# DeltaNet square sums of queries and keys on two column halves of TensorE, logarithms written to both row halves

### Which function is being tuned?

```python
def l2norm(x):
    xf = x.astype(jnp.float32)
    return xf * lax.rsqrt(jnp.sum(xf * xf, axis=-1, keepdims=True) + L2_EPS)

def gdn_mixer(x, S0, conv_buf, chunk, w_in, conv_w, A_log, dt_bias, norm_w, w_out):
...
    qkv, new_buf = causal_short_conv(qkv, conv_buf, conv_w)
    q, k, v = jnp.split(qkv, [GDN_HEADS * GDN_DK, 2 * GDN_HEADS * GDN_DK], axis=-1)
    q = l2norm(q.reshape(B, T, GDN_HEADS, GDN_DK)) * GDN_DK ** -0.5
    k = l2norm(k.reshape(B, T, GDN_HEADS, GDN_DK))
...
    o, S = gated_delta_chunked(q, k, v, log_a, beta, S0.astype(jnp.float32), chunk)
```

### Which lines change?

The six square-sum units (three column ranges of 363 for the queries, three for the keys) become four units of 272 columns. In each, the first 64 columns of the ones matrix multiply the squared queries into output rows 0 to 63, and the other 64 multiply the squared keys into rows 64 to 127 of the same bank. Each unit is preceded by the `alone()` no-operation. ScalarE takes four logarithms a unit: of the query rows into both row halves of the query tile, and of the key rows into both row halves of the key tile. A head has 16 units instead of 18, and the places in the stream that hang on this count move with it.

```diff
--- before.py
+++ after.py
@@ -1376,12 +1376,11 @@
 
 UNIT = KD
 E_Q, E_K, E_V = [[(3 * j + m + 1) * UNIT for m in range(3)] for j in range(3)]
-E_SQ = [E_V[2] + 2 * UNIT + m + 1 for m in range(3)]
-E_SK = [E_SQ[2] + m + 1 for m in range(3)]
-E_Z = [E_V[2] + UNIT, E_V[2] + 2 * UNIT, E_SK[2] + UNIT]
-U_Z, U_SQ, U_SK = (9, 10, 17), 11, 14
-UNITS_A_HEAD = 18
-TILE_END = (3, 6, 9, 18)
+E_S = [E_V[2] + 2 * UNIT + m + 1 for m in range(4)]
+E_Z = [E_V[2] + UNIT, E_V[2] + 2 * UNIT, E_S[3] + UNIT]
+U_Z, U_S = (9, 10, 15), 11
+UNITS_A_HEAD = 16
+TILE_END = (3, 6, 9, 16)
 
 FILL = {"p1": 6, "p2": 5, "P": 2, "Y": 2, "sP": 1, "sY": 1, "s1": 1, "s2": 1, "kS": 2, "u": 1, "dS": 2,
         "kss": 2, "u2": 2, "o2": 2, "o2s": 2, "oss": 0, ("P", 0): 6}
@@ -1564,6 +1563,9 @@
     def unit_acc(u, m):
 
         return c.ps[:, 512 * (PJ + u % 2):512 * (PJ + u % 2) + CH[m][1]]
+
+    def sum_acc(u):
+        return bank(c, PJ + u % 2)[:, 0:SUB]
 
 
     conv_rows = c.work[:, 0:QKV]
@@ -1821,11 +1823,16 @@
                                 mm.then_inc(made, 1)
                             yield
 
-                def square_sums(n, j, u, peeled):
-                    pe.wait_ge(sqd, n * 2 + j + 1)
-                    for m, (o, cnt) in enumerate(CH):
+                def square_sums(n, u, peeled):
+                    pe.wait_ge(sqd, n * 2 + 2)
+                    for m in range(4):
+                        o, cnt = m * SUB, SUB
                         bank_free(n, u + m, peeled)
-                        pe.matmul(unit_acc(u + m, m), const(c, "ones"), rq[j][:, o:o + cnt], start=True, stop=True).then_inc(made, 1)
+                        alone()
+                        for j in range(2):
+                            r = slice(j * 2 * C, (j + 1) * 2 * C)
+                            mm = pe.matmul(sum_acc(u + m)[r, :], const(c, "ones")[:, r], rq[j][:, o:o + cnt], start=True, stop=True)
+                        mm.then_inc(made, 1)
                         yield
 
                 def stream(n, peeled):
@@ -1833,8 +1840,7 @@
                     for j in range(3):
                         yield from tile_products(n, j, [(m, 3 * j + m) for m in range(3)], peeled)
                     yield from tile_products(n, 3, [(m, U_Z[m]) for m in range(2)], peeled)
-                    yield from square_sums(n, 0, U_SQ, peeled)
-                    yield from square_sums(n, 1, U_SK, peeled)
+                    yield from square_sums(n, U_S, peeled)
                     yield from tile_products(n, 3, [(2, U_Z[2])], peeled)
 
                 def out_ahead():
@@ -2169,15 +2175,19 @@
                     act.wait_ge(taken, n * UNITS_A_HEAD + UNITS_A_HEAD)
                     act.activation(zT, nxt[3], ACT.Silu).then_inc(vz, 1)
 
-                def log(n, j, m):
-                    u = (U_SQ, U_SK)[j] + m
+                def logs(n, m):
+                    u = U_S + m
                     act.wait_ge(made, n * UNITS_A_HEAD + u + 1)
-                    o, cnt = CH[m]
-                    act.activation(rq[j][:, o:o + cnt], unit_acc(u, m), ACT.Ln, bias=const(c, "eps_dk" if j == 0 else "eps"),
-                                   scale=float(P) if j == 0 else 1.0).then_inc(taken, 1)
+                    o, cnt = m * SUB, SUB
+                    for j in range(2):
+                        sums = sum_acc(u)[j * 2 * C:(j + 1) * 2 * C, :]
+                        for r in (slice(0, 2 * C), slice(2 * C, P)):
+                            ins = act.activation(rq[j][r, o:o + cnt], sums, ACT.Ln, bias=const(c, "eps_dk" if j == 0 else "eps")[r, :],
+                                                 scale=float(P) if j == 0 else 1.0)
+                    ins.then_inc(taken, 1)
 
                 def root(n, j):
-                    act.wait_ge(taken, n * UNITS_A_HEAD + (U_SQ, U_SK)[j] + 3)
+                    act.wait_ge(taken, n * UNITS_A_HEAD + U_S + 4)
                     act.activation(rq[j], rq[j], ACT.Exp, scale=-0.5).then_inc(rooted, 1)
 
                 def keep_ahead(j):
@@ -2197,7 +2207,7 @@
                     events += [(E_V[0] + 4, lambda: gate(i)), (E_V[0] + 6, lambda: silu(n, 0)), (E_V[1], lambda: silu(n, 1)),
                                (E_V[1] + 1, lambda: squares(n, 0, False)), (E_V[1] + 2, lambda: squares(n, 1, False)),
                                (fill_through("u", 5) + 1, lambda: values(n, False))]
-                    events += [(E[m], lambda j=j, m=m: log(n, j, m)) for j, E in ((0, E_SQ), (1, E_SK)) for m in range(3)]
+                    events += [(E_S[m], lambda m=m: logs(n, m)) for m in range(4)]
                     events += [(fill_through("u", 7) + 1, lambda: root(n, 1)), (fill_through("dS", 7) + 1, lambda: root(n, 0))]
                     if not more:
                         events = [(AHEAD_FROM + HK * (j + 1), lambda j=j: keep_ahead(j)) for j in range(2 * AHEAD)]
@@ -2296,9 +2306,8 @@
                 values(0, True)
                 for m in range(2):
                     take_unit(0, 3, m, True)
-                for j in range(2):
-                    for m in range(3):
-                        log(0, j, m)
+                for m in range(4):
+                    logs(0, m)
                 for j in (1, 0):
                     root(0, j)
                 take_unit(0, 3, 2, True)
```

### Where does the old version spend its time?

The page is one execution under the profiler, slowest core; times in us unless marked ns, Lnnn a source line. Parts: engine busy times, 40 slices in busy tenths (PEclk is TensorE's granted clock), DMA queues, the critical chain, the costliest instruction groups (busy, mean ns, idle before and its releaser), DMA issues. The chain is left out here.

```text
span 3693.0 us, 59187 instructions
## 1 busy us (share of the span) xinstructions
PE 3519.0 (95%) x23050; PEld 2660.0 (72%) x23050; DVE 2023.6 (55%) x3254; ACT 955.4 (26%) x2183; POOL 1558.6 (42%) x1575
## 2 busy tenths in 40 slices
PE   8999999988999999999999989998989999999999
PEld 5666666656778888788677666676668788887887
DVE  4454555553675555666611255556565655556666
ACT  3444444442111111100000045555521111111002
POOL 0111001112459999543411034434414499997432
PEclk9999999997999999999999999999989999999999
DMA  4111111123412211543312310000043222114522
GB/s 155 36 48 48 48 42 36 48 60 119 131 46 70 70 58 58 180 121 100 132 28 63 79 31 7 1 2 2 7 133 83 94 66 74 64 58 128 160 78 86
DMA packets 307944, 263.49 MB, mean 71 GB/s; under 512 B 30650, under 2 KB 283699, under 8 KB 305779
## 3 DMA queue, kind: packets, MB, share of 16 engines
q1 hardware_dynamic: 301988, 252.97, 22.3%
q0 software_dynamic: 2048, 5.25, 0.5%
q10 hardware_dynamic: 3650, 1.64, 0.2%
HBM read 212.81 MB, written 51.08 MB: 71 GB/s over the span
## 5 line engine op out<-in xcount | busy, mean ns | idle before, releaser
L1819 PE MATMUL ps<-xn,work 128*128 128x363 f32 (+1 forms) x1536 | 537.6, 478 | 0.1
L405 PE MATMUL ps<-work 128*128 128x272 f32 x1612 | 385.0, 395 | 16.9 <-PEq L1641 7.3
L405 PEld LDWEIGHTS ps<-work 128*128 128x128 f32 x1612 | 306.8, 191 | 84.7 <-issue 21.3
L972 PE MATMUL ps<-work 128*128 128x272 f32 x1360 | 367.2, 392 | 0.0
L972 PE MATMUL ps<-xT,work 128*128 128x272 f32 x1280 | 340.6, 394 | 9.1 <-POOL work L1275 9.1
L1819 PEld LDWEIGHTS ps<-xn,work 128*128 128x128 f32 x1536 | 267.0, 190 | 113.9 <-issue 4.3
L972 PE MATMUL ps<-xn,work 128*128 128x272 f32 x1280 | 319.8, 392 | 0.0
L3574 POOL TENSOR_SCALAR work<-work 128x640 f32<-128x640 f32 (+7 forms) x256 | 197.3, 780 | 289.0 <-DVE work L3484 288.9
L972 PEld LDWEIGHTS ps<-work 128*128 128x128 f32 x1360 | 258.4, 190 | 53.3
L704 POOL TENSOR_TENSOR xT<-xT,work 128x272 f32<-128x272 f32 x96 | 195.3, 2047 | 229.4 <-DVE work L555 146.4
L972 PEld LDWEIGHTS ps<-xT,work 128*128 128x128 f32 x1280 | 241.7, 190 | 65.6 <-POOL work L1275 16.8
(11 more groups left out here) (504 smaller groups left out, 6055.5 us busy)
## 6 DMA issues: line engine op xcount, KB each, us to landing
work<-in_ffn_w_in_dram SPq DMA_DIRECT2D x160, 256.0 KB, 3.2
xn<-in_ffn_w_out_dram SPq DMA_DIRECT2D x46, 704.0 KB, 4.7
work<-in_gdn_w_in_dram SPq DMA_DIRECT2D x32, 512.0 KB, 4.0
work<-in_ffn_w_out_dram SPq DMA_DIRECT2D x18, 704.0 KB, 4.6
work<-in_gdn_w_out_dram SPq DMA_DIRECT2D x44, 256.0 KB, 3.5
ffn_parked_hidden_late<-work SPq DMA_DIRECT2D x20, 544.0 KB, 2.9
work<-ffn_parked_hidden_late SPq DMA_DIRECT2D x2, 5440.0 KB, 23.3
ffn_parked_residual<-xT SPq DMA_DIRECT2D x2, 4352.0 KB, 12.8
```

The lines of the kernel that those rows point to most:

```text
L405: mm = pe.matmul(acc(n, a), w[:, k, :], t[:, k, :], start=(first and k == 0), stop=(k == hk - 1), skip_group_check=True)
L972: ins = pe.matmul(acc(a, n), w[:, k, :], t[:, k, :], start=(first and k == 0), stop=(k == 1), skip_group_check=True)
L1819: mm = pe.matmul(unit_acc(u, m), w[j % 2][:, k, :], c.xn[:, k, o:o + cnt], start=(k == 0), stop=(k == KD - 1))
```

### How long did it take before?

| | |
|---|---|
| time, median of 3 runs | 3681.47 us (3680.85 to 3686.03) |
| profiled execution's own time | 3694.68 us |
| its span | 3693.0 us |
| PE (TensorE products) busy | 3519.0 us, 95%, x23050 |
| PEld (TensorE weight loads) busy | 2660.0 us, 72% |
| DVE (VectorE) busy | 2023.6 us, 55% |
| ACT (ScalarE) busy | 955.4 us, 26%, x2183 |
| POOL (GpSimd) busy | 1558.6 us, 42% |
| granted TensorE clock, mean | 0.981 of full speed |

### What did the forecast say?

The prediction took the kernel to be bound by TensorE's in-order stream, waiting for small ScalarE copies. Plus 2.7 us in each of seven pipelined heads (19 us) and 3 us in the first made 22 us: 3703 us, range 3691 to 3712.

### What happened to the run time?

New time over old: 1.0111, so slower.

The changed kernel takes 3726.62 us (3723.22 to 3735.89, 4 runs) against 3683.68 us (3680.85 to 3686.03, 4 runs): a ratio of 1.0111, 95% interval 1.0092 to 1.0131. It is slower by 43 us, where 22 were forecast.

The account below looks back on a forecast made before the run.

Parts of the forecast that it names:

- the right side: Whole launch: slower given 0.85, same 0.10, faster 0.05; 22 us of added time predicted.
- the price of a logarithm: ScalarE's square-sum logarithms: each 64x272 one estimated at 0.38 to 0.45 us, twelve for three units 4.6 to 5.4 us.
- the sum: Whole launch: plus 2.7 us in each of seven pipelined heads, 19 us, and plus 3 us in the first: 22 us.
- Waits were counted as time lost: TensorE's stream in a pipelined head: waits move the product of 600.06 to about 602.3 to 603.1, 2.6 us a head.
- The guess that half the rows save nothing: ScalarE's 64-row logarithms: halving the rows was guessed to save no time, within the 0.38 to 0.45 us estimate.
- The first head: First head, where nothing hides the logarithms: 16 times 0.42 less 6 times 0.56, plus 3 us.
- The mechanism: State recurrence: sixteen logarithms replacing six delay the u copy from 599.19 to 601.6 to 602.4 and hold TensorE's banks.
- TensorE's gain: Square sums: six products about 3.7 us a head, four pairs 2 to 2.8 us; the saving is lost in waits.
- the row given for it: Profile row behind the square-sum price: four records take 1.47 to 1.49 us and are two products.
- The moved copy of the last z unit: ScalarE: this copy now precedes the activation at 609.04, which had 0.20 us to spare: plus 0.15 us a head.
- The forecast's other way: Short 64-row logarithms keep pace, TensorE's saving of 1.85 us a head shows in full: 3667 us; faster given 0.05.

### Why the forecast had the right side and half the size

**What made the kernel slower.** ScalarE takes four logarithms a unit, sixteen a head instead of six, and each lasts 482 ns for 64 rows of 272 columns, as long as one of 128 rows (487). Two PSUM banks take the units in turn, so TensorE's in-order stream waits for the logarithms of the unit two before: 0.81, 0.90 and 1.32 us a head. Without the clock's part a head takes 17.37 us (in every head of the kernels with spare products, whose clock stays up there) where it took 13.72, from a product ahead of the logarithms to the products at its end: 3.65 us, 25.6 us in the seven pipelined heads. With the logarithms cut to one a unit, which leaves out the queries', and TensorE's side-by-side products as they are, the kernel took 3687.77 us, ratio 0.9997 (0.9981 to 1.0014): the loss was gone. With TensorE's part as before and each logarithm split in two, it was there again in part: 3703.6 us, 1.0048 (1.0033 to 1.0062). So the added logarithms are the main cause, and the side-by-side products aren't.

**The second cost, TensorE's clock.** Behind the waits the granted clock falls from 1.00 (2.4 GHz) to a mean of 0.62, which is a part of the stretch at the lower level (1.2 GHz), and in three heads of seven it falls again behind 1.97 us of idle time at the end. With four spare products in the waits alone, the clock behind them was 1.00 in all seven heads. With seven, which fill the idle time at the end too, the kernel took 3717.72 us against 3734.88 in the same rounds, 17 us less (9 less than the first measurement of the change, 3726.62). In the profile of the change the clock takes 12.1 us ahead of the end of the heads (133.7 us in seven less 7 times 17.37) and 9 us behind it (three times 3.0), while the profile of before lost 4 us in one head. The whole loop then adds up: 25.6 + 12.1 + 9.0 - 4.0 = 42.7 us, and measured between the same two products (the first of the loop, and the first at the end of the last head) it is 42.9 (814.4 less 771.5). The Trainium skill, page TensorE: Matmul & The Clock Gate, section "HAM oscillation — how this bites in real kernels", warns that waits between bursts of products bring the half clock again and again; its waits are for transfers and longer than these. The trace agrees on the effect, 0.62 behind the waits.

**The steps that failed** are two: the price of a logarithm, and a slower clock that the sum didn't have.

- *Waits were counted as time lost, but not as a cause of a slower TensorE.* The clock had no term in the sum. It is worth 12.1 + 9.0 - 4.0 = 17 us in the loop of the two profiles, the larger part of the error of 21. The runs' own mean clocks agree: over 26 runs of the kernel before, 0.001 less goes with 3.3 us more, and the medians of 0.978 for the changed kernel and 0.985 for the one before then make some 23 us (an estimate from these runs).
- *A 64x272 logarithm was put at 0.38 to 0.45 us.* It lasts 0.482, and twelve in a row take 5.96 us, 0.497 each: they don't overlap. The guess that half the rows save nothing was right. What was missing is that a part of the price doesn't go with the columns: copies from PSUM last 398 ns for 272 columns and 464 to 471 for 363, and 563 less that difference is 0.49 to 0.50 us, where 563 scaled by columns is 0.42. The Trainium skill, page ScalarE: Activation LUTs, section "Rules for kernel authors", has about 0.3 us and 0.83 ns an element for an activation with its bias from memory. By that estimate this one lasts 0.53 us; the measured 0.482 lies between that and the forecast. This term was short by 0.9 us a head: 3.65 measured, 2.7 forecast.
- *The first head was put at 3 us.* The first product of the loop starts 4.0 us later, but not for the reason given. Its sixteen logarithms take 7.95 us where 6.7 were reckoned, yet TensorE's stream behind them goes on only 1.4 us later than before, or 2.3 us if counted from the first square sum, which came 0.9 us sooner. The other 2.6 us lie in the 28 records behind them, which last 11.36 us instead of 8.77 and start at a clock of 0.50, after waits of 2.60, 1.31 and 1.18 us. That is the clock again.

**What held.** The mechanism, the side, and the reading that TensorE's gain wouldn't show. Six products of 363 columns were to cost 3.7 us and four pairs 2 to 2.8: the pairs cost at most 0.66 us each in the stream, 2.6. The 3.7 doesn't follow from the row given for it, by which two products last 1.49 us and six would make 4.5; it is six times 0.61 us, the time from one start to the next, which is the right price. The moved copy of the last z unit was to cost 0.15 us and costs 0.05 (6.78 us against 6.73 from a product of the eighth block to the end).

**Why the saved work brings nothing.** The forecast's other way was a gain of 1.85 us a head. In the kernel with one logarithm a unit there is 1 us less work for TensorE in each head, and no gain. The stream is dealt out in steps between dependent products. Each slot still has as many steps, each as long as before (two pairs take 1.31 us, two products of 363 columns 1.32), with 0.39 us a head more for the changes between half width and full. The two steps that are gone leave the last slot, behind which TensorE waits for ScalarE's exponentials and copies anyway: 1.97 us instead of 0.51.

**What stays open.** The part of the kernel behind this loop isn't touched, yet takes 2790 to 2805 us from profile to profile. The two profiles side by side therefore show 32 us, not 43, and the loop and the first head together 46.9. That spare products in the idle time keep the clock up was shown. What decides in which heads it falls wasn't: the same 1.97 us of idle time is followed by a lower clock in three heads of the changed kernel and in one of the kernel with one logarithm a unit.

### What carries over to other kernels?

Price an activation by its columns and a fixed part, not by its rows (482 ns for 64 rows of 272 columns, 487 for 128): packing two results on the two row halves saves the producer time, and costs the consumer twice if each half must be written to both. Ahead of cutting work from an engine's stream, ask whether the step sits in a slot that hides a latency; if so, the saving turns into idle time at the next wait. Where a change puts waits of about a microsecond into a stream of products, add a term for the slower clock behind them.

### What was unexpected of the hardware?

- Three waits of 0.81, 0.90 and 1.32 us, with 0.6 to 1.1 us of products between them, are followed by a lower clock in six heads of seven (0.62 in the one shown); waits of up to 0.37 us in the kernel with twelve half logarithms are not (1.00).
- Logarithms of half the rows don't overlap: 5.96 us for twelve of 482 ns, and 3.44 us for six of 559. The first two whole logarithms of the kernel before, of 563 ns, do: they take 1.02 us together in the first head.
- Two side-by-side products of 272 columns take 0.66 us of the stream. One product of 363 columns takes 0.61, which is 0.46 for 272 columns if the time goes by columns (an estimate from that row): the two together take as long as 1.4 such products one after the other, not as long as one.
